# Projections of the gated-delta block as 2x2 block products with seven products instead of eight

### What does this kernel compute?

```python
def gdn_mixer(h, w_in, conv_w, a_log, dt_bias, out_norm, w_out):
    ...                                         # proj = h @ w_in
    qkv, z, b, a = proj[..., :s1], proj[..., s1:s2], proj[..., s2:s3], proj[..., s3:]
    qkv = jax.nn.silu(causal_depthwise_conv(qkv, conv_w))       # four taps along the tokens
    q = l2norm(qkv[..., :GDN_QK_W].reshape(B, L, GDN_QK_HEADS, GDN_DK)) * (GDN_DK ** -0.5)
    k = l2norm(qkv[..., GDN_QK_W:2 * GDN_QK_W].reshape(B, L, GDN_QK_HEADS, GDN_DK))
    v = qkv[..., 2 * GDN_QK_W:].reshape(B, L, GDN_V_HEADS, GDN_DV)
    ...
    beta = jax.nn.sigmoid(b)
    g = -jnp.exp(a_log) * jax.nn.softplus(a + dt_bias)
    o = gated_delta_rule_chunked(q, k, v, beta, g)
    o = rmsnorm(o, out_norm) * jax.nn.silu(z)
    return o.reshape(B, L, GDN_V_W) @ w_out
```

### What was edited?

The two projections of a pair (q/k, v0/v1, z0/z1), over two halves of the input rows (k-tiles 0 to 3 and 4 to 7) and two halves of the tokens, are a 2x2 block product. It is now computed with seven block products (four matmuls each) of sums of blocks, in the order 1, 2, 6, 5, 7, 3, 4. Products alternate between two banks; 6, 7, 3 and 4 are added in the bank to what it still holds. ScalarE evicts products 1, 6, 5, 4, VectorE adds 2, 7, 3 from the bank to the evicted tile (`combine`). The sums of token blocks are built once at the start (two by VectorE, two by GpSimd), two blocks of the normalised input are stored negated; the sums of weight blocks are built by GpSimd for every pair (four adds of 128x512 each, 24 pairs). The scaled copy for the convolution is made from the raw tile in one piece (`tap`). The inversion keeps twelve portions of four matmuls (all of Q, five of V); the scan has two of V and seven of Z, 36 matmuls. Two weight loads of 512 KB replace one of 1024 KB for v and z; two memsets move to GpSimd.

```diff
+        ORDER7 = "1265734"
+        BY_ACT, BY_DVE = "1654", "273"
+        GAPS = tuple("Q" + y for y in ORDER7) + tuple("V" + y for y in ORDER7[0:5])
+        LAST_GAPS = tuple("Z" + y for y in ORDER7[0:4])
+        SCAN_SIDE = tuple("V" + y for y in ORDER7[5:]) + tuple("Z" + y for y in ORDER7)
+        LAST_SIDE = tuple("Z" + y for y in ORDER7[4:]) + ("w1a", "w1b")
...
-            def dense(name, n, ks=range(KD)):
...
+            def product(name, n, ks=range(KHB)):
+                x, y = name
+                a11, a12, a21, a22 = quarters(x)
+                w, tok, sum_ = {"1": (a11, tok_nb11, None), "2": (a12, tok_b21, None), "6": (sum_2, tok_2, "ws2"), "5": (sum_1, tok_1, "ws1"),
+                                "7": (a21, tok_3, "ws3"), "3": (a12, tok_nb22, "ws4"), "4": (a22, tok_4, None)}[y]
...
                 o = PS[:, side_bank(name, n), 0:HALF]
                 for k in ks:
-                    ins = mm(o, wslot(slot_, 256)[:, k, m * P:(m + 1) * P], hn[:, k, b * HALF:(b + 1) * HALF],
-                             start=(k == 0), stop=(k == KD - 1))
+                    ins = mm(o, w[:, k * P:(k + 1) * P], tok[:, k, :], start=(k == 0 and y in "125"), stop=(k == KHB - 1), skip_group_check=y in "6734")
...
-                todo = [(x, k) for x in scan_side(i) for k in range(EARLY if x[0] in EARLY_ROWS else KD)]
+                todo = [(x, k) for x in scan_side(i) for k in range(EARLY if x[0] in EARLY_ROWS else KHB)]
...
+        @block.gpsimd
+            def sums(x, n):
+                g = TRIO_NO[x, n]
+                a11, a12, a21, a22 = quarters(x)
+                last = TRIOS[g - 1] if g > 0 else None
+                pool.wait_ge(*up(SLOT_SEM[x], 32 * (n + 1)))
+                if last:
+                    pool.wait_ge(*up("side_mm", side_no(last[0] + "5", last[1])))
+                G.tensor_tensor(sum_1, a21, a22, ALU.add).then_inc(s["ws1"], 1)
+                pool.wait_ge(*up("ws1", g + 1))
+                G.tensor_tensor(sum_2, sum_1, a11, ALU.add).then_inc(s["ws2"], 1)
+                G.tensor_tensor(a21, a21, a11, ALU.add).then_inc(s["ws3"], 1)
+            def late_sum(x, n):
+                g = TRIO_NO[x, n]
+                a12 = quarters(x)[1]
+                pool.wait_ge(*up("ws2", g + 1))
+                pool.wait_ge(*up("side_mm", side_no(x + "2", n)))
+                G.tensor_tensor(a12, a12, sum_2, ALU.add).then_inc(s["ws4"], 1)
...
+            def evict(name, n):                 # ScalarE
+                x, y = name
+                src = ready(name, n)
...
+                row, b = {"1": (0, 0), "6": (0, 1), "5": (1, 1), "4": (1, 0)}[y]
+                A(whole(x, row)[:, b * HALF:(b + 1) * HALF], src, ACT.Silu if name == "Z4" else ACT.Copy,
+                  scale=-1.0 if y in "16" else 1.0).then_inc(s["ap"], 1)
+            def tap(c, n):                      # ScalarE, replaces raw() for q, k, v0, v1
...
+                A(acc[c % 2], pre[c % 2][:, 3:3 + L], ACT.Copy, scale=CONV[:, 3, tile:tile + 1]).then_inc(s["accd"], 1)
...
+            def combine(name, n):               # VectorE
+                x, y = name
+                dve.wait_ge(*up("side_mm", side_no(name, n)))
+                dve.wait_ge(*up("ap", AP_NO[x + {"2": "1", "7": "5", "3": "6"}[y], n]))
+                row, b = {"2": (0, 0), "7": (1, 1), "3": (0, 1)}[y]
+                o = whole(x, row)[:, b * HALF:(b + 1) * HALF]
+                V.tensor_tensor(o, o, PS[:, side_bank(name, n), 0:HALF], ALU.subtract if y == "3" else ALU.add)\
+                    .then_inc(s["dp"], 1)
...
             def invert(i):                      # VectorE
                 for l in range(1, LEVELS):
+                    if l > 1 and nxt:
+                        combine("Q" + "_273"[l - 1], n)
                     pairs(i, l)
...
                 if nxt:
                     bounded(n)
+                    combine("V2", n)
                     convolve(1, n)
...
             def scan(i):                        # VectorE, after the state step of chunk c
                     if c == 0:
                         mod_part(i, 2)
+                        combine("V3" if nxt else "Z7", n if nxt else i)
...
+                    if c == 2:
+                        normalise(n)
+                        combine("Z2", i)
...
+                    if c == 4:
+                        pair_mask(0, n)
+                        pair_matrix(n)
+                        combine("Z7", i)
+                    if c == 5:
+                        combine("Z3", i)
```

More of the change, by code:

```diff
@@ L154 @@
 assert _at == P
-GDN_SIDES = 189
+GDN_EVS = 93
 REUSED = {
@@ L352, in beside @@
         def beside(i, l, part):
             nxt = i + 1 < QK_HEADS
[L354 to L359, removed]
+            g = 2 * (l - 1) + part
             own = lambda name: [(name, i, 0, 1)]
@@ L361, in beside @@
             out = lambda name: [(name, i - 1, 0, 1)] if i > 0 else []
[L362 to L367, removed]
+            if nxt:
+                big_ = [(GAPS[g], i + 1, 0, KHB)]
+            elif g < 8:
+                big_ = [(EARLY_ROWS[g // 4], i, 3 * (g % 4), 3 * (g % 4) + 3)]
+            else:
+                big_ = [(LAST_GAPS[g - 8], i, 0, KHB)]
@@ L369, in scan_side @@
+            first = {(6, 0): own("m2")}
+            last = {(1, 0): own("v0na"), (1, 1): out("ms") + own("m0") + own("v0nb"), (2, 0): own("v1na"),
+                    (2, 1): own("v1nb"), (3, 0): own("m1"), (3, 1): own("mt") if i == FOLDS[0] else [],
+                    (4, 0): own("kna"), (4, 1): own("knb")}
+            return first.get((l, part), []) + big_ + last.get((l, part), [])
         def scan_side(i):
@@ L371, in scan_side @@
                 return [(x, i) for x in LAST_SIDE]
[L372 to L376 removed]
+            return [(x, i if x[0] == "Z" else i + 1) for x in SCAN_SIDE]
+        SIDE = [(x, 0) for x in ("Q1", "Q2", "Q6", "Q5", "Q7", "g0a", "g0b", "g1a", "g1b", "Q3", "Q4",
+                                 "V1", "V2", "V6", "V5", "V7", "V3", "V4")]
         SMALL0 = len(SIDE)
@@ L385, in two_blocks @@
         SIDES = len(SIDE)
-        assert SIDES == GDN_SIDES
         NUMBER = {x: k + 1 for k, x in enumerate(SIDE)}
+        EV_NO = {x: k + 1 for k, x in enumerate(x for x in SIDE if x[0] not in PRODUCTS)}
+        AP_NO = {x: k + 1 for k, x in enumerate(x for x in SIDE if x[0] in PRODUCTS and x[0][1] in BY_ACT)}
+        DP_NO = {x: k + 1 for k, x in enumerate(x for x in SIDE if x[0] in PRODUCTS and x[0][1] in BY_DVE)}
+        TRIOS = [(x[0][0], x[1]) for x in SIDE if x[0] in PRODUCTS and x[0][1] == "1"]
+        TRIO_NO = {x: k for k, x in enumerate(TRIOS)}
+        assert len(EV_NO) == GDN_EVS, len(EV_NO)
         BANK = {}
@@ L392, in two_blocks @@
                 BANK[x_] = {"g0a": 2, "g0b": 3, "g1a": 0, "g1b": 1}[x_[0]]
-            elif k_ < SMALL0 or x_[0] in DENSE + EARLY_ROWS or x_[0] in OUT_MEANS and x_[1] == QK_HEADS - 1:
+            elif x_[0] in PRODUCTS + EARLY_ROWS or x_[0] in OUT_MEANS and x_[1] == QK_HEADS - 1:
                 BANK[x_] = 6 + dense_ % 2
@@ L415, in before, with weights, quarters, whole @@
             return SIDE[k] if k >= 0 else None
+        def weights(k, row):
+            return slot[k][:, row * 8 * P:(row + 1) * 8 * P]
+        tok_b12, tok_nb11, tok_b21, tok_nb22 = hn[:, 0:KHB, HALF:L], hn[:, 0:KHB, 0:HALF], hn[:, KHB:KD, 0:HALF], hn[:, KHB:KD, HALF:L]
+        tok_1, tok_2, tok_4 = (tsum[:, k * KHB * HALF:(k + 1) * KHB * HALF].rearrange("p (k n) -> p k n", k=KHB) for k in range(3))
+        tok_3 = tok_b12
+        sum_1, sum_2 = wsum[:, 0:KHB * P], wsum[:, KHB * P:2 * KHB * P]
+        TRIO = {"Q": 0, "V": 1, "Z": 2}
+        SLOT_SEM = {"Q": "s0", "V": "s1", "Z": "s2"}
+        def quarters(x):
+            k = TRIO[x]
+            return [weights(k, r)[:, c * KHB * P:(c + 1) * KHB * P] for r in range(2) for c in range(2)]
+        def whole(x, row):
+            if x == "Z":
+                return act6[:, 4 + row, :]
+            return pre[row][:, 3:3 + L]
         def gate_no(name):
@@ L2801, in _ @@
                 for h in range(2):
-                    ins = mm(PS[g:g + 32, 4 + h, 0:HALF], wba[:, k, :], hn[:, k, h * HALF:(h + 1) * HALF], start=(k < 4),
+                    w = nwba if (k < KHB) == (h == 0) else wba
+                    ins = mm(PS[g:g + 32, 4 + h, 0:HALF], w[:, k, :], hn[:, k, h * HALF:(h + 1) * HALF], start=(k < 4),
                              stop=(k >= 4))
@@ L2822, in begin @@
                 last = before(name, n)
-                if last:
-                    pe.wait_ge(*up("side_ev", side_no(*last)))
+                if last and last[0] not in PRODUCTS:
+                    pe.wait_ge(*up("side_ev", ev_no(*last)))
                     if last[0][0] == "g":
                         pe.wait_ge(*up("dmin_d", gate_no(last[0])))
+                elif last and last[0][1] in BY_ACT:
+                    pe.wait_ge(*up("ap", AP_NO[last]))
+                elif last:
```

(173 more changed lines are left out.)

136 lines of the change are left out of this document (77 added, 59 removed).

### What does the profiler show before the change?

How to read it: one execution, slowest core, us unless ns; L and a number is a source line. 1 busy time by engine, 2 the same in 40 slices (tenths; PEclk the granted TensorE clock), 3 DMA queues, 4 the chain that set the end, 5 groups by cost and what they waited for, 6 DMA issues and landing times.

```text
span 2085.4 us, 37531 instructions
## 1 busy us (share of the span) xinstructions
PE 2041.3 (98%) x16287; PEld 1567.7 (75%) x16287; DVE 1058.9 (51%) x2149; ACT 627.5 (30%) x1279; POOL 0.2 (0%) x4
## 2 busy tenths in 40 slices
PE   7999999999999999999999999999999999999999
PEld 5787887887887887666766484765675688888888
DVE  3555565565564124656555036642476564466522
ACT  3433233233241123344443134322455220000000
POOL 0000000000000000000000000000000000000000
PEclk9999999999999999999999999999999999999999
DMA  5324324324233421121122321111100224232230
GB/s 191 95 82 131 108 87 125 106 83 123 85 92 93 102 95 44 33 66 33 33 74 61 82 66 61 43 43 40 39 23 5 77 65 132 81 101 81 70 118 21
DMA packets 204077, 161.02 MB, mean 77 GB/s; under 512 B 16960, under 2 KB 198778, under 8 KB 203530
## 3 DMA queue, kind: packets, MB, share of 16 engines
q1 hardware_dynamic: 203914, 158.63, 25.6%
HBM read 154.26 MB, written 4.35 MB: 76 GB/s over the span
## 4 chain that ended last, share of the span: by engine, by line
PE 93%; DVE 4%; ACT 1%; issue 1%; DMA 1%; SPq 0%; DVEq 0%; ACTq 0%
PE PS L2840 17%; PE PS L2055 13%; PE PS L2065 6%; PE PS L929 5%; PE PS L1805 4%; PE PS L869 3%; PE PS L1807 3%; PE PS L491 3%; PE PS L1810 3%; PE PS L1980 2%; PE PS L468 2%; PE PS L998 2%; PE PS L911 2%; PE PS L912 2%; PE PS L2975 1%; PE PS L2987 1%
## 5 line engine op out<-in xcount | busy, mean ns | idle before, releaser
L2840 PE MATMUL PS<-hn_all,ring 128*128 128x264 f32 x1536 | 396.7, 394 | 0.0
L2840 PEld LDWEIGHTS PS<-hn_all,ring 128*128 128x128 f32 x1536 | 277.9, 190 | 46.2 <-issue 3.7
L929 PE MATMUL PS<-big,ring 128*128 128x256 f32 (+1 forms) x384 | 111.9, 450 | 0.0
L929 PEld LDWEIGHTS PS<-big,ring 128*128 128x128 f32 x384 | 72.6, 190 | 35.6 <-issue 28.9
L1805 PE MATMUL PS<-ring,hn_all 128*128 128x256 f32 x384 | 88.0, 382 | 0.0
L2055 PE MATMUL PS<-scr 128*128 128x256 f32 x352 | 83.8, 380 | 1.0 <-DVE scr L2558 0.9
L2055 PE MATMUL PS<-hn_all,scr 128*128 128x256 f32 x352 | 83.3, 379 | 0.4 <-DVE hn_all L2566 0.4
L1805 PEld LDWEIGHTS PS<-ring,hn_all 128*128 128x128 f32 x384 | 71.3, 190 | 10.7 <-issue 0.8
L3446 DVE SCALAR_TENSOR_TENSOR scr<-scr,vecs 128x528 f32<-128x528 f32 x96 | 73.4, 764 | 8.2 <-ACT scr L3174 6.5
L2055 PEld LDWEIGHTS PS<-scr 128*128 128x128 f32 x352 | 66.6, 190 | 11.0 <-DVE scr L2558 2.1
L2055 PEld LDWEIGHTS PS<-hn_all,scr 128*128 128x128 f32 x352 | 66.8, 190 | 9.9 <-DVE hn_all L2566 0.8
(11 more groups left out here) (525 smaller groups left out, 3841.7 us busy)
## 6 DMA issues: line engine op xcount, KB each, us to landing
ring<-in_w_mod SPq DMA_DIRECT2D x24, 1024.0 KB, 6.3
ring<-in_gdn_w_in SPq DMA_DIRECT2D x16, 1024.0 KB, 6.7
ring<-in_w_in SPq DMA_DIRECT2D x12, 1024.0 KB, 5.4
hn_all<-in_w_ffn_in SPq DMA_DIRECT2D x22, 512.0 KB, 5.2
ring<-in_w_ffn_in SPq DMA_DIRECT2D x22, 512.0 KB, 5.2
ring<-in_gdn_w_in SPq DMA_DIRECT2D x16, 512.0 KB, 5.0
ring<-in_gdn_w_out SPq DMA_DIRECT2D x8, 1024.0 KB, 7.8
ring<-in_mla_w_in SPq DMA_DIRECT2D x8, 1024.0 KB, 5.4
```

Source lines behind the costliest of these rows:

```text
L929: ins = mm(PS[:, MOUT[j % 2], x], wslot(m % 4, P, 16)[:, k, :], oq[:, k, x], start=(k == 0), stop=(k == 15))
L2840: ins = mm(o, wslot(slot_, 256)[:, k, m * P:(m + 1) * P], hn[:, k, b * HALF:(b + 1) * HALF], start=(k == 0), stop=(k == KD - 1))
```

### How long did it take before?

| what | value |
| --- | --- |
| median of 3 runs (lowest, highest) | 2085.92 us (2085.92, 2088.01) |
| span of the profiled execution | 2085.4 us |
| TensorE busy in the span | 2041.3 us (98%) |
| VectorE busy | 1058.9 us (51%) |
| ScalarE busy | 627.5 us (30%) |
| GpSimd busy | 0.2 us, 4 instructions |
| 0 to 693 us (up to the output projection): TensorE, VectorE, ScalarE busy | 669.59, 382.80, 235.48 us |
| one scan, 269.70 to 307.30 us: TensorE, VectorE, ScalarE busy | 37.60, 22.66, 11.50 us |
| one inversion, 307.30 to 346.70 us: the same | 39.24, 23.24, 15.38 us |
| granted TensorE clock in these stretches | 1.00 (0.99 over 0 to 693 us) |

### What happened to the run time?

The kernel needs nearly the same time, 0.29% more.

The changed kernel takes 2093.73 us (median) where the kernel before, measured beside it, takes 2086.60: a ratio of 1.0029, 95% interval 1.0017 to 1.0042. It is slower, by 6 us by the ratio and 7 us by the medians, with 192 matmul records less on TensorE. Ratios are formed from the fast executions alone, without one of the six of the changed kernel that took 2966.5 us at a granted clock of 0.65, and are not quotients of these medians.

The account below looks back on a forecast made before the run. TensorE, hardly idle, was taken as the bound, with VectorE close behind in scans. Scans gain 12 us, inversions give back about 3, prologue and last pair near 1, adds take 2 off: 2078 us, 8 in 10 between 2064 and 2094.

Parts of the forecast that it names:

- 42.7 us of matmuls go, of which the seven inner scans keep only 1.7 us each, because VectorE is close behind: Gated-delta stage: 192 of 1536 matmul records go, 42.7 us if TensorE alone set the time; scans gain 12 us over seven.
- The inversions give back about 3 us: Inversions: about 0.4 us lost per head pair where an addition precedes a copy TensorE awaits, about 3 us.
- The prologue and the last round together come out near 1 us: Prologue and last head pair: together near 1 us, stated without a breakdown.
- GpSimd's adds delay VectorE by 2 us in all: GpSimd's 96 adds of 128x512, without a row in the profile: 2 us taken off for delays of VectorE.
- strongest way to the other side: Eight head pairs: adds slow VectorE's two-input operations or come late, 3 us each, ending at 2102 us; no separate chance.
- Rival: the new order of the prologue alone: Prologue, experiments' rival: later q/k, longer normalisation cost time; first inversion product at 85 us or later, 2092 or more; no chance.

### Why the forecast of a gain was wrong

The forecast was 2078 us, 8 in 10 between 2064 and 2094, with 0.23 for slower by over 0.2%. The measured 2093.73 us lies inside the range, at its very end, but on the other side of the kernel before.

**The main cause.** GpSimd's adds (the sums of weight blocks and of token blocks) hold VectorE. With all of them cut to 4 columns the changed kernel takes 0.9955 of the time before (0.9938 to 0.9972), with all of them whole 1.0029 (1.0017 to 1.0042), each measured beside the kernel before: they cost 0.74%, about 15 us (9 to 22 from the ends of the intervals), more than the change gains elsewhere. Most of it falls in the prologue, which is all that runs ahead of the first inversion, on the gate chain, a row of small dependent operations on VectorE and ScalarE that makes the gates: the first inversion product comes at 86.94 us with the adds and at 74.98 us with small ones, 12.0 us apart. With all arithmetic kept, and only the adds moved off the gate chain, the kernel takes 0.9987 of the time before. The kernel before, given nothing but twelve adds of 128x512 in that stretch, takes 1.0024.

**How.** A copy, an operation with a scalar or one with two inputs on VectorE, if it takes its tensors from SBUF alone and begins while an add runs, does not finish before the add: so it is with all 14 in the trace of the changed kernel. (One transpose, 0.44 us, did end before the add in which it began.) Against their lengths in the kernel before, six operations of the gate chain grow by 0.87 + 2.12 + 1.12 + 1.02 + 1.05 + 1.00 us, and the normalisation of q and k, which the sums of the first Z overlap, by 0.80 (2.05 against 1.25): 8.0 us in all. The Trainium skill has the reason in "SBUF — State Buffer", section "Who interferes with whom": VectorE and GpSimd share one pair of ports, and a VectorE instruction with two SBUF inputs contends there with a GpSimd instruction that reads SBUF. Copies and scalar operations can contend as well, it says, in a mode that uses both of VectorE's port pairs: "Whoever issues first gets the shared pair for the whole instruction; the other **fully blocks** (not throttle)." The traces agree, with 2.38 us for a 96-column operation on two SBUF inputs that took 0.26, and 1.24 us for a copy that took 0.19. An operation that reads one operand from the bank keeps its length: all 72 of the additions that VectorE now makes from the banks take 407 to 432 ns, whether an add of GpSimd runs or not. The other way in which the adds could cost time, sums that come late for their product, does not show: in the trace of the changed kernel TensorE has no wait that GpSimd ended.

The waits then cost TensorE's clock as well. Prologue, 36 to 64 us: busy time of the engines in the stretch (TensorE first, its weight loads, VectorE, ScalarE, GpSimd), then the granted clock, for the kernel before, the changed kernel, and the changed kernel with all adds on 4 columns:

```profile
36.00:64.00 28.00, 28.00 (x137) 23.70 (x136) 15.31 (x33) 15.92 (x34) 0.00 (x0) 1.00 0.14 38
```

```profile
36.00:64.00 28.00, 22.01 (x88) 16.65 (x85) 17.89 (x28) 4.69 (x14) 12.27 (x8) 0.82 0.00 0
```

```profile
36.00:64.00 28.00, 27.06 (x129) 21.41 (x127) 17.81 (x36) 14.30 (x29) 4.77 (x12) 1.00 0.14 38
```

A granted clock of 0.82 is a mean of 2.4 GHz and 1.2 GHz: the trace shows the lower level from 46.1 to 49.5 and from 56.3 to 63.2 us, after the waits of 2.63 and 3.37 us. Eight matmul records of a projection that take 1.94 us from 51.05 us on take 3.49 from 60.04 us on. How the 12.0 us divide between held operations and clock was not measured apart.

**The steps of the forecast, one by one.**

- *42.7 us of matmuls go, of which the seven inner scans keep only 1.7 us each, because VectorE is close behind.* Right, and near in size: each scan went from 35.33 to 33.93 us, 1.40. The cut in a scan is 12 matmuls of 0.445 us; one of them lies ahead of the scan's first product, which leaves 4.9 us. The six new waits for VectorE take back 3.5 us, by start times (in one chunk the product that waits starts 0.87 us after the one matmul ahead of it, which takes 0.445: 0.43 us of wait). The adds play no part in it: with all of them on 4 columns the scans still take 33.93 us.
- *The inversions give back about 3 us.* The sum is near (3.8 us), but by luck. The forecast put 0.4 us into each, for an addition ahead of a copy. In the traces 3.1 of it is the first inversion, into which the convolution of v0 has moved, and in which half clock was granted for 6.8 us against 3.4 before; which of the two it is stays open, but it isn't the adds, for it is as long with small ones (46.2 us against 43.0 before). Some 0.5 us in each of six more come from the output gating that an add holds. Single ones among these six differ by up to 1.9 us up and 1.4 us down, some with stalls for which the traces name no releaser. The last inversion is 2.7 us shorter: the kernel before takes 41.86 us for it, with such a stall of 2.40 us and a stretch at half clock, but only 39.66 us when it is given twelve adds in the prologue, where the stall is 1.4 us and that stretch is missing. With 39.66 us in place of 41.86 the inversions would give back near 6 us, an estimate from these two traces.
- *The prologue and the last round together come out near 1 us.* This step, counted as a gain, failed: the prologue lost 12.3 us. The forecast has no term for the gate chain there, whose 96-column operations on VectorE are the ones that an add of 1.3 to 3.3 us hurts most.
- *GpSimd's adds delay VectorE by 2 us in all.* This was the mis-sized term: about 15 us. The forecast named the mechanism as its strongest way to the other side, slowed two-input operations, but spread it as 3 us over each of eight rounds, where most of the adds are. It sits where the short operations are: 12.0 us before the first round, about 0.5 us in a round. The few adds beside the chain of the prologue count more than all those of the rounds. The rest of the sum came out: without this term the forecast was 10 us less than before, and the kernel with all adds on 4 columns takes 9.4 us less by its ratio. That is in part luck, for its pieces missed by 1 to 2 us each (the scans brought 9.8 us of 12, the prologue lost 0.4 where it was to gain).
- *Rival: the new order of the prologue alone.* It explains none of the slowdown, but it does eat the prologue's share of the gain. There are eight matmuls less ahead of the first inversion product (3.6 us at 0.445 us), and yet it comes at 74.98 us without the adds, against 74.60 before.

### What carries over to other kernels?

Before giving work to an idle engine, ask which operations of the busy ones share something with it, and look for the place where those are short and in a chain: a hold costs the rest of the running add, however small the operation that waits. Where both must run, put the long adds beside operations that read from the banks, or beside a stretch in which the other engine waits anyway. And a cut of filler is worth only what the slowest dependent step behind it leaves: count the wait of each chunk before counting the matmuls.

### What did the runs show of the hardware that was not expected?

- The hold also falls on operations with one SBUF input: an 88x60 copy went from 0.19 to 1.24 us, an 88x96 operation with a scalar from 0.20 to 1.32. The latter began 7 ns after the add.
- It works in both directions. GpSimd's add of 128x512 takes 1.26 us alone; the last weight sum of a pair took 2.34 to 2.35 us in seven of 24 cases. In each of the seven it began some 0.03 us after VectorE's normalisation of q and k (two inputs, 128x1056), which kept its 1.25 us. The one that began first went on.
- A memset of GpSimd, which reads nothing, held an 88x96 operation with a scalar too: 0.69 us instead of 0.21, ending 0.07 us after the memset.
- An idle time of TensorE in the profile is less than what a wait costs: in one chunk of a scan, a product with 0.26 us of idle time ahead of it starts 0.43 us later than 0.445 us per matmul would have it.
